# Channel sums folded on VectorE, weight parts and attention products reordered, in an encoder layer on one core

**Trace summary.** How to read it: one execution, slowest core, us unless ns; L and a number is a source line. 1 busy time by engine, 2 the same in 40 slices (tenths; PEclk the granted TensorE clock), 3 DMA queues, 4 the chain that set the end, 5 groups by cost and what they waited for, 6 DMA issues and landing times.

```text
span 1384.8 us, 17813 instructions
## 1 busy us (share of the span) xinstructions
PE 1304.0 (94%) x6920; PEld 658.5 (48%) x6920; DVE 393.3 (28%) x861; ACT 343.1 (25%) x506; POOL 234.2 (17%) x111
## 2 busy tenths in 40 slices
PE   6999689988999999999999999999999999999997
PEld 5999689977893333333333333332333322233332
DVE  5999746502223111121111111112111111111111
ACT  5555588423423111111111111111111111111111
POOL 5898255842410000000000000000000000000000
PEclk9999899998998999999999999999999999999999
DMA  8555143862356999999999999999999999999994
GB/s 253 180 186 183 61 153 131 316 223 84 120 206 241 417 418 418 418 419 417 417 416 418 419 418 418 418 416 417 419 418 419 418 416 417 418 418 418 418 418 166
DMA packets 132155, 462.66 MB, mean 334 GB/s; under 512 B 12436, under 2 KB 65812, under 8 KB 99221
## 3 DMA queue, kind: packets, MB, share of 16 engines
q1 hardware_dynamic: 131970, 461.93, 84.4%
q10 hardware_dynamic: 146, 0.21, 0.1%
HBM read 461.06 MB, written 1.05 MB: 334 GB/s over the span
## 4 chain that ended last, share of the span: by engine, by line
PE 47%; SPq 24%; DMA 14%; DVE 7%; ACT 5%; issue 4%; POOL 0%; DVEq 0%; ACTq 0%; POOLq 0%
SPq L326 19%; PE bank L959 15%; DMA ring<-in_exp_w_up 11%; PE bank L980 7%; PE bank L749 5%; PE bank L753 5%; PE bank L751 5%; SPq L369 5%; DMA hT<-in_exp_w_up 2%; PE bank L952 2%; PE bank L730 2%; PE y_ps L924 1%; ACT w_hi L461 1%; PE bank L773 1%; DVE val L1335 1%
## 5 line engine op out<-in xcount | busy, mean ns | idle before, releaser
L959 PE MATMUL bank<-ring,lru_a 128*64 128x512 f32 x1536 | 365.1, 620 | 14.2 <-DMA ring<-in_exp_w_up 14.2
L444 POOL TENSOR_TENSOR w_lo<-ring,w_hi 128x1024 fp32r<-128x1024 f32 x96 | 228.6, 2407 | 163.8 <-ACT w_hi L461 156.3
L959 PEld LDWEIGHTS bank<-ring,lru_a 128*64 128x64 f32 x1536 | 108.0, 141 | 262.7 <-issue 216.8
L749 PE MATMUL bank<-x_hi,w_hi 128*128 128x256 f32 x576 | 164.0, 285 | 12.9 <-DVE mid_lo L1024 6.5
L980 PE MATMUL bank<-ring,lru_a 128*64 128x512 f32 x768 | 174.6, 596 | 0.0
L1329 DVE TENSOR_SCALAR val<-bank 128x512 f32<-128x512 f32 x32 | 22.1, 692 | 513.9 <-PE bank L959 513.9
L751 PE MATMUL bank<-x_hi,w_lo 128*128 128x256 f32 x576 | 162.6, 282 | 0.0
L681 ACT ACTIVATE val<-val 128x512 f32<-128x512 f32 x32 | 20.2, 632 | 511.8 <-DVE val L1329 511.8
L749 PEld LDWEIGHTS bank<-x_hi,w_hi 128*128 128x128 f32 x576 | 110.3, 192 | 15.0 <-issue 6.9
L461 ACT ACTIVATE w_hi<-ring 128x1024 fp32r<-128x1024 f32 x94 | 94.0, 1052 | 74.0 <-DMA ring<-in_xa_w_q 34.4
L751 PEld LDWEIGHTS bank<-x_hi,w_lo 128*128 128x128 f32 x576 | 109.9, 191 | 0.2
(11 more groups left out here) (250 smaller groups left out, 1399.0 us busy)
## 6 DMA issues: line engine op xcount, KB each, us to landing
ring<-in_exp_w_up SPq DMA_DIRECT2D x192, 1024.0 KB, 19.0
ring<-in_exp_w_down SPq DMA_DIRECT2D x96, 1024.0 KB, 23.1
ring<-in_w_in SPq DMA_DIRECT2D x24, 1024.0 KB, 5.2
gl<-in_exp_w_up SPq DMA_DIRECT2D x16, 1024.0 KB, 19.2
xr<-in_exp_w_up SPq DMA_DIRECT2D x16, 1024.0 KB, 17.4
glu<-in_exp_w_up SPq DMA_DIRECT2D x16, 1024.0 KB, 19.2
hT<-in_exp_w_up SPq DMA_DIRECT2D x16, 1024.0 KB, 20.5
ring<-in_xa_w_kv SPq DMA_DIRECT2D x8, 1024.0 KB, 5.3
```

Source lines behind the costliest of these rows:

```text
L444: pool.tensor_tensor(w_lo[:, n % PRE_SLOTS, ks, :], pre_slot[n % PRE_SLOTS][:, ks, :], w_hi[:, b, ks, :], ALU.subtract).then_inc(w_lo_read ...
L749: nc.tensor.matmul(d, w_hi[:, b, k, cols], hi[:, k, :], start=k + m == 0, stop=False, skip_group_check=True)
L959: last = nc.tensor.matmul(dst[CAP * half:CAP * (half + 1), :], xg[:, k % 4, CAP * (k // 4):CAP * (k // 4 + 1)], w[:, col + 512 * half:col ...
```

**Starting point.**

| | us |
|---|---|
| median of 3 runs | 1385.55 |
| lowest, highest | 1383.59, 1387.49 |
| the profiled execution's own time | 1386.53 |
| its span in the profile | 1384.8 |
| TensorE busy in the span | 1304.0 (94%) |
| VectorE, ScalarE, GpSimd busy | 393.3, 343.1, 234.2 |
| mean granted TensorE clock | 0.971 |

**Task.**

```python
h = rms_norm(x, g)                                   # sum over 1024 channels of x*x
z = h @ w_in                                         # columns: x_rnn, g_rnn, c_val, c_gate, gate_A, gate_B
xc = depthwise_conv(x_rnn, ..., 4 taps)
y_a = (rg_lru_bidirectional(xc, ...) * gelu(g_rnn)) @ w_rnn_out    # two scans with gates
#   a = exp(-8 softplus(-lam) * sigmoid(xc @ w_a + b_a)); u = sqrt(1 - a*a) * sigmoid(xc @ w_i + b_i) * xc
c = depthwise_conv(c_val * sigmoid(c_gate), ..., 31 taps)
y_b = silu(layer_norm(c)) @ w_conf_out               # mean and variance over 1024 channels
x = x + (sigmoid(gate_A) * y_a + sigmoid(gate_B) * y_b) @ w_out
q, (k, v) = rms_norm(x, g2) @ w_q, rms_norm(mem, g3) @ w_kv        # 4 heads
x = x + softmax(q k^T / 16) v @ w_o
x = x + top4_of_32_experts(rms_norm(x, g4))          # 32 experts, 1024 -> 2048 -> 1024 each
return rms_norm(x, final_norm_g)                     # 256 tokens, 1024 channels, float32
```

**Change tried.** It moves or changes these things:

- Four of the five channel sums (`sum_m2`, `ln_mean`, `ln_var`, `sum_x1`) are first folded from eight tiles to one by a `reduce_sum` on VectorE; TensorE then makes one product with ones. Behind `sum_x2`, 12 small products into an unused bank are added.
- The 26 small VectorE steps that make the recurrence's constants from `lam` move from before the first high part to behind the first norm and the memory's sum.
- `ga` 0 and 1 are multiplied ahead of the recurrence gates, `ga` 2 between them, into a tile that no convolution holds; the high parts made behind `ga` 2, `gb` 1, `gb` 2, `gb` 3 and `wo` 1 move from ScalarE to VectorE, others move in ScalarE's order.
- `v` 2 moves from before `q` to behind the scores; the root of `sum_x1` comes before the high parts behind `wo` 2 and `wo` 3, and the softmax exponentials before those behind `q` 1 to 3.
- The last norm's gain row is broadcast by its DMA and no longer by two products and two copies.
- The second half of `x` is loaded by ScalarE's queue; small loads and a memset come later.

The diff, cut to its core (names of semaphores and tiles left out):

```diff
@@ -61,16 +61,17 @@
     + [(n, i) for i in range(1, 4) for n in ("cg", "cv", "xr", "gr", "k")]
-    + [(n, i) for i in range(4) for n in ("ra0", "ri0")]
-    + [("ga", 0), ("ln_mean", 0), ("ga", 1), ("ga", 2), ("ln_var", 0), ("ga", 3), ("gb", 0), ("gb", 1)]
+    + [("ga", 0), ("ga", 1)] + [(n, i) for i in range(2) for n in ("ra0", "ri0")]
+    + [("ga", 2)] + [(n, i) for i in range(2, 4) for n in ("ra0", "ri0")]
+    + [("ln_mean", 0), ("ga", 3), ("gb", 0), ("ln_var", 0), ("gb", 1)]
     + [("yb", i) for i in range(4)] + [("ya", i) for i in range(4)]
-    + [("wo", i) for i in range(4)] + [("v", 0), ("sum_x1", 0), ("v", 1), ("v", 2)]
+    + [("wo", i) for i in range(4)] + [("v", 0), ("sum_x1", 0), ("v", 1)]
     + [("q", i) for i in range(4)]
-    + [("score", h) for h in range(HEADS)] + [("v", 3)]
+    + [("score", h) for h in range(HEADS)] + [("v", 2), ("v", 3)]
     + [("o", i) for i in range(4)] + [("logitT", 0), ("logit", 0)]
-    + [("htok", i) for i in range(4)] + [("gfin", 0), ("gfin", 1), ("rank", 0)]
+    + [("htok", i) for i in range(4)] + [("rank", 0)]
@@ -253,6 +254,12 @@
+        lam_ps = y_ps[:, 0, 0:5 * KT * 2].rearrange("p (a k d) -> p a k d", a=5, k=KT)
+        gate_a_tile = lambda m: (sig[:, m // 2, T * (m % 2):T * (m % 2 + 1)] if m < 4 else gate_a[:, m, :])
+        gate_a_pair = lambda i: (pair(sig[:, i]) if i < 2 else gate_a[:, 2 * i:2 * i + 2, :])
@@ -302,9 +307,7 @@
         def _(sp):
-            for half in range(2):
-                ks = slice(HALF * half, HALF * (half + 1))
-                sp.dma_start(xT[:, ks, :], xT_d[:, ks, :]).then_inc(x_in[half], 16)
+            sp.dma_start(xT[:, 0:HALF, :], xT_d[:, 0:HALF, :]).then_inc(x_in[0], 16)
@@ -336,7 +339,7 @@
                     sp.dma_start(memT, memT_d).then_inc(mem_in, 16)
-                if n == 3:
+                if n == 8:
@@ -359,8 +362,8 @@
                     load_first(5)
-                if CHUNKS[n] == ("v", 2):
-                    sp.wait_ge(merged, 4)
+                if CHUNKS[n] == ("q", 3):
+                    sp.wait_ge(mg_done, 4)
@@ -376,7 +379,7 @@
                     load_first(slot)
-            wait_product(sp, "gfin", 1)
+            sp.wait_ge(xf_ssq, 2 * TT)
@@ -435,9 +438,10 @@
-            pool.memset(lru_gate_w, 0.0).then_inc(zeroed, 1)
             for s, chunk in enumerate(SPLIT):
+                if s == 2:
+                    pool.memset(lru_gate_w, 0.0).then_inc(zeroed, 1)
@@ -450,6 +454,7 @@
         def _(a):
+            a.dma_start(xT[:, HALF:KT, :], xT_d[:, HALF:KT, :]).then_inc(x_in[1], 16)
@@ -483,6 +486,9 @@
             split_w("cv", 0)
+            root(2, stat("sum_m2"))
+            a.wait_ge(lam_abs, 1)
+            a.activation(lam[:, 2], lam_ps[:, 0], ACT.Exp).then_inc(lam_exp, 1)
@@ -496,7 +502,6 @@
                 if i == 0:
-                    root(2, stat("sum_m2"))
@@ -513,11 +518,11 @@
-            def lru_sigmoids(d):
+            def lru_sigmoids(d, pairs):
                     a.wait_ge(lru_scanned, KT)
-                for i in range(4):
+                for i in pairs:
@@ -553,82 +558,86 @@
             def merge_gate(name, i):
-                col, dst = (P_GATE_B, gate_a) if name == "ga" else (P_GATE_B + 1, gate_b)
+                col = P_GATE_B if name == "ga" else P_GATE_B + 1
                 for m in range(2):
-                    a.activation(dst[:, 2 * i + m, :], ps(name, i)[:, m * T:(m + 1) * T], ACT.Sigmoid,
+                    dst = gate_a_tile(2 * i + m) if name == "ga" else gate_b[:, 2 * i + m, :]
+                    a.activation(dst, ps(name, i)[:, m * T:(m + 1) * T], ACT.Sigmoid,
+            for i in range(2):
+                a.wait_ge(glu_ready, 3 + i)
+                merge_gate("ga", i)
+                split_after("ga", i)
+            lru_sigmoids(0, (0, 1))
+            a.wait_ge(conv_ready, 4)
+            merge_gate("ga", 2)
+            lru_sigmoids(0, (2, 3))
+            a.wait_ge(centred, 1)
+            a.activation(ln_squares, cv[:], ACT.Square).then_inc(ln_sq, 1)
             a.wait_ge(lam_ready, 1)
-            lru_sigmoids(0)
-            a.wait_ge(conv_ready, 4)
-            merge_gate("ga", 0)
-            split_after("ga", 0)
             lru_powers(0)
-            a.wait_ge(centred, 1)
-            a.activation(ln_squares, cv[:], ACT.Square).then_inc(ln_sq, 1)
-            split_after("ga", 1)
             lru_roots(0)
-            split_after("ga", 2)
             root(3, stat("ln_var"))
-            merge_gate("ga", 1)
-            merge_gate("ga", 2)
             split_after("gb", 0)
+            merge_gate("gb", 1)
                              scale=par[:, m, P_LN_G:P_LN_G + 1]).then_inc(swish_ready, 1)
-            merge_gate("gb", 1)
-            split_after("gb", 1)
-            lru_sigmoids(1)
+            lru_sigmoids(1, range(4))
             lru_exponentials(1)
-            split_after("gb", 2)
             lru_roots(1)
-            split_after("gb", 3)
                 a.activation(lru_hi[:, 2 * i:2 * i + 2, :], scan_in[i], ACT.Copy).then_inc(lr_hi, 1)
-                if i == 1:
-                    split_after("yb", 1)
+            split_after("yb", 1)
             split_after("yb", 3)
-            a.dma_start(gfin_row, g_final).then_inc(gfin_in, 16)
+            a.dma_start(gfin, g_final.to_broadcast([P, D])).then_inc(gfin_in, 16)
+            split_after("wo", 0)
                 a.activation(lru_a[:, pr, :], xT[:, pr, :], ACT.Square).then_inc(x1_sq, 1)
-                split_after("wo", i)
+            a.activation(fin[:, 2:3], ones[:, 0:1], ACT.Sqrt)
             split_x(lru_u, h_ready, h2_hi, start=KT)
+            a.activation(fin[:, 2:3], ones[:, 0:1], ACT.Exp)
+            split_after("wo", 2)
             copy_v(1)
-            copy_v(2)
+            split_after("wo", 3)
                 a.activation(qT[:, 2 * i:2 * i + 2, :], pair(ps("q", i)), ACT.Copy).then_inc(q_ready, 1)
-                split_after("q", i)
+                if i == 0:
+                    split_after("q", 0)
                                  accum_out=sm[:, 2, h, t:t + 1]).then_inc(sexp_ready, 1)
+            split_after("q", 1)
+            copy_v(2)
+            split_after("q", 2)
@@ -657,11 +667,6 @@
                              accum_out=t1[:, t, 1:2]).then_inc(texp_ready, 1)
-            for i in range(2):
-                wait_product(a, "gfin", i)
-                a.activation(gfin[:, 512 * i:512 * (i + 1)], ps("gfin", i)[:], ACT.Copy).then_inc(gfin_ready, 1)
@@ -711,6 +716,12 @@
+            def sum_partitions(name, n):
+                pe.wait_ge(summed, n)
+                nc.tensor.matmul(product_bank(name)[:, 0:T], ones[:], csum[:], start=True,
+                                 stop=True).then_inc(product, 1)
@@ -756,17 +767,20 @@
+            for i in range(12):
+                nc.tensor.matmul(bank_a[:, 0:P], ones[:], ident[:], start=True, stop=True)
                     if (name, i) == ("cg", 0):
-                        sum_channels("sum_m2", lru_u, (m_sq, 1))
+                        sum_partitions("sum_m2", 1)
-            def lru_gates_of(d):
-                for i in range(4):
+            def lru_gates_of(d, pairs):
+                for i in pairs:
@@ -774,18 +788,19 @@
+            project_parts("ga", 0, h1_parts)
+            project_parts("ga", 1, h1_parts)
             pe.wait_ge(xc_ready, 4)
-            lru_gates_of(0)
-            project_parts("ga", 0, h1_parts)
-            sum_channels("ln_mean", cv, (conv_ready, 4))
-            project_parts("ga", 1, h1_parts)
+            lru_gates_of(0, (0, 1))
             project_parts("ga", 2, h1_parts)
-            sum_channels("ln_var", ln_squares, (ln_sq, 1))
+            lru_gates_of(0, (2, 3))
+            sum_partitions("ln_mean", 2)
             project_parts("gb", 0, h1_parts)
+            sum_partitions("ln_var", 3)
             project_parts("gb", 1, h1_parts)
-            lru_gates_of(1)
+            lru_gates_of(1, range(4))
@@ -795,9 +810,8 @@
             project("v", 0, memT, token_major=True)
-            sum_channels("sum_x1", lru_a, (x1_sq, 4))
+            sum_partitions("sum_x1", 4)
             project("v", 1, memT, token_major=True)
-            project("v", 2, memT, token_major=True)
@@ -809,6 +823,7 @@
+            project("v", 2, memT, token_major=True)
@@ -873,10 +888,6 @@
                 last.then_inc(product, 1)
-            pe.wait_ge(gfin_in, 16)
-            for i in range(2):
-                nc.tensor.matmul(product_bank("gfin", i)[:], ones[0:1, :], gfin_row[:, 512 * i:512 * (i + 1)],
-                                 start=True, stop=True).then_inc(product, 1)
@@ -1038,29 +1052,37 @@
             v.wait_ge(par_in, 16)
-            lam_in = par[:, :, P_LAM:P_LAM + 2]
-            nc.vector.scalar_tensor_tensor(lam[:, 0], lam_in, -1.0, lam_in, ALU.mult, ALU.min).then_inc(lam_abs, 1)
-            v.wait_ge(lam_exp, 1)
-            step(nc.vector.tensor_scalar(lam[:, 2], lam[:, 1], 2.0, None, ALU.add))
```

(77 more changed lines are left out.)

**Forecast.** TensorE's one ordered list was taken as the bound, the expert stage moving as a block, so losses in the first 430 us count. 11 + 2 + 5 + 0 + 1 = 19 us, plus 1 to 2 us from the clock: 1365 us, range 1355 to 1378.

**After the run.** New time over old: 0.9885, so faster.

| | before | after |
|---|---|---|
| median, us | 1385.96 (4 runs) | 1369.76 (4 runs) |
| lowest, highest, us | 1383.59, 1387.49 | 1368.72, 1371.03 |
| span in the profile, us | 1384.8 | 1367.8 |
| TensorE, VectorE, ScalarE busy, us | 1304.0, 393.3, 343.1 | 1290.3, 412.0, 333.0 |

The ratio of after to before is 0.9885 (95% interval 0.9868 to 0.9902): 16.2 us faster.

The account below looks back on a forecast made before the run.

Parts of the forecast that it names:

- I count 11 of these 13.1 us as gained, and 2 us for the sum: Around the attention: of TensorE waits of 5.0, 5.7 and 2.4 us, 11 us gained; 2 us from one sum product replacing eight.
- 1 to 2 us for that in the whole kernel: Whole kernel: 1 to 2 us more gained from a clock that falls less in the gaps.
- to cover the softmax: At the attention: v 2 and v 3 cover the softmax, behind which TensorE stood 2.4 us; counted within the 11 us.
- Net gain 5 us: Recurrence gates: merge-gate chunks fill TensorE's 11.8 us wait; only what the ScalarE and VectorE chain sheds counts, 5 us.
- 2 us gained: At the start: the 26 constant steps (5.8 us) no longer stand before the first high part, gaining 2 us.
- net 0: Later, the moved constant steps delay the convolutions on VectorE by as much or a little more; counted as 0.
- The gain row's products give 1 us: Last norm's gain row: dropping its products was claimed to gain 1 us.
- The strongest way to slower: About 19 us of VectorE work lands on convolutions and scans, attention's gap moves to a later load: near 1391 us; slower 0.03.

**Why the prediction was right in its sum and wrong in most of its terms.**

The time was foretold as 1365 us and came out at 1369.8, 16.2 us faster than before. The sum held in part by luck, because errors offset each other: the attention gave more than was foretold, the mixer less than nothing. The mechanism at the attention was foretold rightly.

The main cause is ScalarE's order ahead of the attention. Before the change ScalarE, which works through its list in order, made high parts (fp32r copies) of late-landing query weights between the squares of the new residual and the root of their sum. In the kernel before, the root came at 330.6 us although the last product of the output projection `wo` ended at 297.5; after the change it comes at 308.3, with that product's end at 300.5. With only the attention's part of the change the kernel took 1365.5 us against 1385.3 (ratio 0.9867, 0.9848 to 0.9887); with only the rest it took 1388.4, 3.1 us more than before. With the old order of squares and high parts put back into the change, `v` 2 also ahead of `q`, it took 1392.1 us, against 1366.0 with `v` 2 ahead and the new order: 26.0 us. In that kernel the sum's fold, the VectorE reduction from eight tiles to one, starts behind the last delayed square, so the figure is that of the old order and the fold together. Moving just two high parts back ahead of the root cost 8.8 us.

**"I count 11 of these 13.1 us as gained, and 2 us for the sum": too small.** The place and the mechanism were right, the term was mis-sized: 80.0 us from `v` 0 to the transposed probabilities became 58.8, 21.2 us less. The waits were only the visible part, 13.1 us before and 1.1 after. The sum's eight products had kept TensorE busy for 4.8 us against 0.6 for the one; the 2.07 us that the prediction read as the whole sum were the last two of its eight products, behind the wait. The 128 fp32 products of `v` took 30.7 us in this part before and 28.1 after, at a mean of 403 and 379 ns each, since the granted clock, 0.87 of full speed from 300 to 340 us before, is 1.00 there after. So a wait on TensorE also costs what the lower clock takes from the products around it; I had set 1 to 2 us for that in the whole kernel, and these products alone gave 2.6, and the 192 query products 1.9 (25.0 us before, 23.1 without the wait after). Elsewhere the clock took this back: 2.4 us in `wo` and 1.7 us ahead of the expert stage, both below. The mean granted clock of the profiled execution is 0.971 before and after.

**`v` 2 behind the scores, "to cover the softmax": not a gain by itself.** With `v` 2 put back ahead of `q` and all else as changed, the kernel took 1366.0 us against the change's 1369.8; 2.4 us of that lie in a stretch with the same instructions and another clock (last section). The softmax is covered by `v` 3 alone once the exponentials no longer stand behind loads; that place is worth 2.8 us, read from the traces of two kernels with the old order, one with and one without it. In the old order `v` 2's place could still count, since it decides whether the last of the three loads is issued behind `v` 0 or behind `v` 1; that was not run by itself.

**"Net gain 5 us" at the recurrence gates: wrong, and this is the step that failed.** The 11.8 us wait was filled as foretold, but the chain behind it, over ScalarE and VectorE, got no shorter: the second direction's first sigmoid came at 208.5 us before and 208.1 after. Of the six high parts that ScalarE made between the first gate and that sigmoid three were left, and folds took the place of the others in the chain. A fold, taken as 1.3 to 2.6 us from a cast, took 3.7 to 3.8 us. While VectorE folds the squares it scans nothing, and ScalarE stands 8.2 us for the root of the variance, 0.8 before. With three folds undone (memory, mean, variance) the kernel took 1364.9 us, 4.9 under the change; that sigmoid came 4.4 us earlier, 3.6 of them by the variance's fold.

The small gain that the gates' stage did keep ended in a wait for a load. The product `ya`, ahead of `wo`, began at 248.4 us instead of 250.8, but TensorE then waited 3.6 us within `wo`, where it had waited 0.7. The products behind that wait need a copy of the last merged activations, and ScalarE makes it behind the high part of `wo` 2's weights, which began at 275.8 us after and 275.2 before. It is the order that was mended ahead of the attention, left here as it was; no run moved that copy. And behind the longer wait the products ran slower: over 6 us the granted clock was 0.55, before 1.00, and the rest of `wo` took 21.4 us instead of 19.0. With only the part of the change outside the attention it was 0.52 behind a wait of 3.4 us, with only the attention's part 1.00 behind one of 1.0 us. So of the 3.0 us by which `v` 0 came later, 0.6 are the wait's end and 2.4 the clock.

Why those weights came no sooner is argued. In both traces a run of loads begins with the last chunk of `w_rnn_out`, issued behind the last product ahead of `ya` at 248.7 and 248.5 us, and the DMA engines then move 8.81 MB (before) and 9.79 MB (after) up to 276 us; 0.52 MB of the latter is the broadcast gain row, which was 4 KB before. No run took the row away.

**"2 us gained" at the start, and "net 0" later: a gain that did not last.** The first projection product starts at 17.1 instead of 18.9 us. Then TensorE waits 4.0 us for the memory's fold, and the first product of `k` starts at 49.5 instead of 47.9 us. The convolution that the recurrence gates wait for ends 1.6 us later than before (151.4 against 149.8 us), and the first gate starts 0.6 us behind that, since the merge-gate products ahead of it end only at 152.0.

**"The gain row's products give 1 us": about 0.1.** They were hidden behind VectorE's choice of the experts. From the first `htok` product to `rank` it is 4.0 us before and 3.9 after, and TensorE now waits 1.7 us for the mask instead. From `rank` to the first expert product it then is 12.1 us instead of 10.4, with the granted clock at 0.50 in its last 8 us; in the kernel with the attention's part left out, which lacks these products too, it is 9.7. So this loss is the clock's and not that of the products' absence alone.

The strongest way to slower, folds and casts on the convolution and scan chain with the attention's gap kept, came true in its first half alone, which with the rest of the mixer's changes cost 3.1 us when they were run without the attention's part.

**What to carry to other kernels.**

An engine that works its list in order hands every wait in it to all that stands behind. Look for preparatory work on late-landing data that stands ahead of the one short operation on which the next stage hangs, and put it behind; here the attention's part, of which this is the main piece, gave 19.7 us. An idle gap filled on one engine is worth only as much as the chain behind it gets shorter, and work moved to "the engine with slack" must be priced where it lands in that chain, by a row of the same operation and access pattern.

**What the runs showed of the hardware.**

A VectorE reduction of 128x2048 to 128x256, adding along the tile index (elements 256 apart), took 3.67 to 3.76 us in each of its four places, where an elementwise pass over as many elements took 2.28. The Trainium skill's page "VectorE: DVE Perf Modes", section "Rules for kernel authors", says to expect this operation at the basic rate on a hot path and to consider restructuring; one element per cycle at the 0.96 GHz of the same page would be 2.1 us by an estimate from that page. The trace agrees that it is the slower one, but the measured time is 1.7 times that estimate. Whether the distance between the elements is the reason was not tried.

The stretch from the first `htok` product to the first expert product has the same list of instructions in all kernels without the gain row's products, but takes 13.6 us in the one with `v` 2 put back ahead of `q` (and in the one without the attention's part) and 16.0 us in the change. The granted clock tells them apart; the windows (us, TensorE busy, weight loads, VectorE, ScalarE and GpSimd busy, PEclk, DMA share, GB/s) of the change, and then of the one with `v` 2 put back:

```profile
398.60:406.60 8.00, 4.84 (x32) 3.41 (x32) 5.62 (x29) 4.58 (x10) 0.00 (x0) 0.84 0.70 292
406.60:414.60 8.00, 7.31 (x22) 2.18 (x18) 2.46 (x9) 2.48 (x3) 0.00 (x0) 0.50 0.01 2
```

```profile
397.40:405.40 8.00, 4.83 (x32) 3.43 (x32) 5.62 (x29) 4.58 (x10) 0.00 (x0) 0.87 0.71 292
405.40:411.00 5.60, 4.91 (x20) 1.37 (x16) 2.38 (x9) 2.48 (x3) 0.00 (x0) 0.80 0.01 3
```

In the change TensorE, 4.84 us busy in the first 8, then works the whole second window at half clock, the lower of its two levels (1.2 GHz); in the other it has most of the higher one (2.4 GHz). With two high parts ahead of the root, with the old order of high parts and with three folds undone the second window also shows 0.50. So two kernels can differ by 2.4 us behind the point where their instructions differ. What sets where the clock falls stays open, and each kernel was traced in one execution.
